# Expert 1 moves from its own code into the expert loop on three engines

### What does this kernel compute?

```python
def routed_moe(h, w_router, b_router, w_gate_up, b_gate_up, w_down, b_down):
    ...
    top_val, top_idx = lax.top_k(logits, TOP_K)          # 4 of 32 experts
    gates = jax.nn.softmax(top_val, axis=-1)
    ...
    def expert_block(args):
        e, tok, g = args
        xb = xt[tok]
        gu = xb @ w_gate_up[e] + b_gate_up[e]            # 1024 -> 2048
        x_glu = jnp.minimum(gu[:, :D_FF], SWIGLU_LIMIT)
        x_lin = jnp.clip(gu[:, D_FF:], -SWIGLU_LIMIT, SWIGLU_LIMIT)
        act = x_glu * jax.nn.sigmoid(SWIGLU_ALPHA * x_glu) * (x_lin + 1)
        y = act @ w_down[e] + b_down[e]                  # 1024 -> 1024
        return y * g[:, None].astype(y.dtype)
    ...
```

### Which lines change?

`turns` gets an argument that says how many experts at the start have code of their own. TensorE, ScalarE and VectorE use its default of 1: expert 0 alone, experts 1 to 30 in the loop, expert 31 alone. SyncE, whose loads of expert 1 differ from those of later experts, keeps 2. The bodies of the experts aren't changed; what distinguishes expert 0 and expert 31 in them (`first == 0`, `first == EXPERTS - 1`) is as it was.

```diff
-        def turns(eng, body):
-
-            body(0, 0)
-            body(1, 0)
-            with eng.Fori(0, EXPERTS - 3) as group:
-                body(2, group)
+        def turns(eng, body, alone=1):
+
+            for e in range(alone):
+                body(e, 0)
+            with eng.Fori(0, EXPERTS - 1 - alone) as group:
+                body(alone, group)
             body(EXPERTS - 1, 0)
...
-            turns(sp, load_expert)
+            turns(sp, load_expert, alone=2)
```

### What did one profiled run look like?

The page is one execution under the profiler, slowest core; times in us unless marked ns, Lnnn a source line. Parts: engine busy times, 40 slices in busy tenths (PEclk is TensorE's granted clock), DMA queues, the critical chain, the costliest instruction groups (busy, mean ns, idle before and its releaser), DMA issues.

```text
span 1338.9 us, 17492 instructions
## 1 busy us (share of the span) xinstructions
PE 1209.8 (90%) x6806; PEld 530.2 (40%) x6811; DVE 327.6 (24%) x648; ACT 144.0 (11%) x274; POOL 42.7 (3%) x33
## 2 busy tenths in 40 slices
PE   5599999988897999798999988999998888989997
PEld 2256878843332333333333333333333232333332
DVE  4745755442110211111111110211111111211111
ACT  2012143021000100000100010100100000000000
POOL 2600000011000000000000000000000000000000
PEclk9799999997798999998999998999999999999999
DMA  9933866783176999996999999999999999999997
GB/s 323 350 135 126 279 231 246 280 332 142 74 254 223 420 418 419 415 371 255 419 419 416 417 417 418 355 372 420 418 419 418 418 419 416 417 417 418 418 418 290
DMA packets 100360, 462.87 MB, mean 346 GB/s; under 512 B 8122, under 2 KB 9174, under 8 KB 67458
## 3 DMA queue, kind: packets, MB, share of 16 engines
q1 hardware_dynamic: 98368, 460.14, 86.2%
q10 hardware_dynamic: 1810, 1.38, 0.3%
q0 software_dynamic: 144, 0.79, 0.2%
HBM read 461.23 MB, written 1.05 MB: 345 GB/s over the span
## 4 chain that ended last, share of the span: by engine, by line
PE 58%; DMA 26%; SPq 7%; DVE 5%; issue 3%; ACT 1%; DVEq 0%; ACTq 0%
DMA ring<-in_w_gate_up 24%; PE ps L1375 22%; PE ps L1403 11%; PE ps L1091 10%; SPq L400 6%; PE ps L1164 3%; PE ps L1342 2%; PE ps L1424 2%; PE ps L1194 2%; DMA ring<-in_w_ada 2%; DVE modacc L724 1%; PE ps L1366 1%; PE ps L1386 1%; ACT work L654 1%; PE ps L1101 1%
## 5 line engine op out<-in xcount | busy, mean ns | idle before, releaser
L1375 PE MATMUL ps<-ring,featT 128*64 128x512 f32 x2224 | 507.5, 604 | 35.4 <-DMA ring<-in_w_gate_up 34.4
L1375 PEld LDWEIGHTS ps<-ring,featT 128*64 128x64 f32 x2224 | 154.4, 138 | 371.7 <-issue 259.5
L1403 PE MATMUL ps<-ring,work 128*64 128x512 f32 x992 | 223.8, 595 | 13.1 <-ACT work L654 13.1
L970 DVE TENSOR_SCALAR featT<-ps 128x512 f32<-128x512 f32 x35 | 24.2, 692 | 533.9 <-PE ps L1375 533.6
L1403 PEld LDWEIGHTS ps<-ring,work 128*64 128x64 f32 x992 | 70.1, 137 | 144.0 <-issue 124.2
L1091 PE MATMUL ps<-featT,ring 128*128 128x256 f32 x480 | 107.1, 381 | 0.0
L650 ACT ACTIVATE featT<-featT 128x512 f32<-128x512 f32 x35 | 22.1, 632 | 780.0 <-DVE featT L970 780.0
L1091 PEld LDWEIGHTS ps<-featT,ring 128*128 128x128 f32 x480 | 90.0, 190 | 14.0 <-issue 1.5
L984 DVE TENSOR_TENSOR work<-ps,g_row 128x512 f32<-128x512 f32 x32 | 22.1, 692 | 264.8 <-PE ps L1403 264.8
L724 DVE SCALAR_TENSOR_TENSOR modacc<-ring,vec,modacc 128x512 f32<-128x512 f32 x72 | 67.5, 937 | 2.3
L1342 PEld LDWEIGHTS ps<-a_row,modacc 128*128 128x128 bf16 x1120 | 50.9, 100 | 38.5 <-issue 30.8
(11 more groups left out here) (200 smaller groups left out, 669.3 us busy)
## 6 DMA issues: line engine op xcount, KB each, us to landing
ring<-in_w_gate_up SPq DMA_DIRECT2D x254, 1024.0 KB, 18.8
ring<-in_w_down SPq DMA_DIRECT2D x123, 1024.0 KB, 22.1
ring<-in_w_ada SPq DMA_DIRECT2D x12, 2048.0 KB, 10.4
ring<-in_w_in SPq DMA_DIRECT2D x10, 2048.0 KB, 8.2
ring<-in_w_o SPq DMA_DIRECT2D x2, 2048.0 KB, 10.9
ov<-in_w_down SPq DMA_DIRECT2D x4, 1024.0 KB, 12.0
ring<-in_w_conv_out SPq DMA_DIRECT2D x1, 2048.0 KB, 7.8
ring<-in_w_attn_out SPq DMA_DIRECT2D x1, 2048.0 KB, 8.1
```

The source lines that it names most:

```text
L970: dve.tensor_scalar(glu, ps[:, banks[0], :], LIMIT, None, ALU.min).then_inc(sems["glu_ready"], 1)
L1375: ins = pe.matmul(ps[64 * j:64 * j + 64, bank, :], src[:, k * SLOTS:(k + 1) * SLOTS], w[:, o:o + BANK], start=False, stop=(k == KC - 1), s ...
L1403: ins = pe.matmul(ps[64 * j:64 * j + 64, bank, :], src[:, k * P + half * SLOTS:k * P + (half + 1) * SLOTS], w[:, c % 2, j * BANK:(j + 1) * ...
```

### How long did it take before?

| what | value |
|---|---|
| time, median of 3 runs (lowest to highest) | 1343.18 us (1336.9 to 1344.72) |
| profiled execution: its own time, and its span | 1340.6 us, 1338.9 us |
| TensorE busy | 1209.8 us, 90% |
| VectorE, ScalarE busy | 327.6 us, 144.0 us |
| mean DMA rate over the span | 346 GB/s |
| instruction queue of the DMA (q8) | 30 packets, 0.49 MB |

### What was expected?

The prediction took the steady state to be bound by loading the experts' weights. From 1343.2 us it subtracted 8 us at expert 7, counting nothing for the wait behind expert 1, giving 1335.2; it predicted 1335 us, range 1328 to 1343.

### Faster or slower?

Run time went down by 1.2%.

The kernel with the change took 1324.68 us (median of 4 runs, 1322.25 to 1327.93), the kernel before, with one more run beside it, 1342.19 us (median of 4). The ratio is 0.9877, with a 95% interval of 0.9856 to 0.9898: faster by 1.2%, some 16.5 us (13.7 to 19.3); the two medians lie 17.5 us apart. The profiled execution's span is 1320.6 us, where before's was 1338.9 us.

What follows compares the result with a forecast made beforehand.

Steps and rivals of the forecast that it cites:

- the wait behind expert 1: TensorE's 6.75 us wait for code behind expert 1: it stays, perhaps shrinking by 1 to 2 us, not counted in the sum.
- Expert 7 becomes like expert 15: Around expert 7 in the loop: with the long branch already run by expert 1, it takes 8.0 us less.
- the compared stretch: From the preceding expert's down projection end to the successor's gate-up matmuls end: expert 7 takes 81.85 us, expert 15 73.86.
- The premise: In TensorE's loop: code of both branches stays resident once each has run, read from expert 15's path; basis for 8.0 us.
- the weights' transfers carry the saving to the end: Steady state: TensorE time lost while the ring is full delays transfers equally, so all 8.0 us at expert 7 count.
- The strongest counter-case: Expert 1 in the loop fetches code a second time, costing another 5.08 us; expert 7 keeps its waits; 1348 us.
- The chance of 0.90: Whole kernel: chance 0.90 of a time within 1%, against 0.07 for faster and 0.03 for slower by over 1%.

### Why was the prediction wrong?

**The main cause of the gain is that TensorE no longer waits for code at expert 7.** The long branch (more than 64 tokens) is taken by experts 1, 7 and 15. As long as expert 1 had a copy of its own, TensorE waited for code three times: 6.75 us behind expert 1, at the first turn of the loop; 2.57 us going into expert 7, which was the first to run the loop's long branch (it sat idle for 5.19 us there, but the first 2.6 of them would have gone to VectorE's one-hot anyway); and 5.08 us coming out of it. With expert 1 in the loop one of the three is left, of 4.77 us behind expert 1, and between 540 and 640 us the six transfers of the instruction queue are gone. From expert 6 to expert 9 that makes 10.5 us: 2.40 going in (2.79 us of idle time are left, all until VectorE's one-hot), 5.08 coming out, 2.16 in the matmuls behind that wait, which had run at a lower clock, and 0.90 in the gate-up of expert 6.

Four kernels show it. With the change on TensorE alone the kernel took 1326.93 us (ratio 0.9904), with the change on ScalarE and VectorE alone 1341.09 us (0.9996), where the kernel before took 1342.09. With expert 1 sent down the short branch in the new kernel, waits of 2.16 and 4.94 us and six transfers were back at expert 7. With expert 2 of the old kernel sent down the long branch, expert 7 was free of them, and expert 6 to expert 9 took 111.63 us for 120.50. So it is the first run of the long branch inside the loop that costs, and the change lets expert 1 be that first run. There it costs less than at expert 7: behind expert 1 TensorE had waited for code before too, and ahead of expert 1's gather the new kernel sits idle for 2.56 us, until VectorE's one-hot is there, as the old one did for 2.27. Why no wait for code shows there, no run isolates.

This is the mechanism that was predicted, and its sum was too small: 8.0 us forecast, some 16.5 measured, 1324.68 us where the range ended at 1328. The step that failed is the sizing of two terms, each 2.5 us too small: the wait behind expert 1, put at nothing, and expert 7, put at 8.0. Together they are 5.0 of the 8.5 us that the forecast was short.

- *The wait behind expert 1 stays and perhaps shrinks by 1 to 2 us, left out of the sum:* it shrank from 6.75 to 4.77 us, and no reason had been given for putting it at nothing. From expert 1 to expert 3 the profile is 3.8 us shorter (84.79 for 88.58), 2.0 of it in the wait. The other 1.8 us lie in expert 1's own bias and gate-up matmuls, and they aren't the change's: these took 30.4 us before and 28.5 after, but 28.5 also with expert 2 of the old kernel lengthened, whose TensorE program is the old one. With TensorE's part alone, where these matmuls took 30.5 us, the stretch is 2.5 us shorter (86.06), and this is the better measure of the term. The wait went with four packets of the instruction queue before and two after; why fewer came was not tried.
- *Expert 7 becomes like expert 15, 8.0 us less:* the mechanism held, the size was short by 2.5, for 10.5 us were measured (120.50 and 109.97 us from expert 6 to expert 9). The 8.0 came from comparing the times of experts 7 and 15, and the yardstick was disturbed itself: expert 15's gate-up matmuls took 27.47 us in the chain of waits, those of expert 7 before and after 25.78, which is 1.7 us. Another 0.9 us lay ahead of the compared stretch, in the gate-up of expert 6: with its bias matmuls it took 15.24 us before, 0.56 of them idle for weights, and 14.34 after. The premise, that the code of both branches stays once each has run, held only from the second long expert on: the short branch had run just before the first one, and coming out of it had to wait for code all the same.
- *That the weights' transfers carry the saving to the end:* held. From expert 9 to the end the old profile takes 692.5 us, the new one 692.6.
- *What is left over:* 10.5 and 2.5 are 13.0 us, a little under the interval of 13.7 to 19.3, and close to the 12.9 us that TensorE's part alone gave by its ratio. What the remaining 3.5 of the 16.5 us are is open: the part of ScalarE and VectorE is worth at most 2.8 us by its interval. Of the 4.06 us by which expert 1 starts earlier in the new profile nothing is shown to be the change's: its bias matmuls start at 359.44 us before, 355.38 after, 360.60 with the change on TensorE alone, 358.50 on the two others alone, and 356.82 in the old kernel with expert 2 lengthened. Some 2.3 us of the difference is the clock: the 32 down matmuls of expert 0, the same work each time, take 9.69 us before and 8.40 after (9.81 with TensorE's part alone, 8.49 with the others' part alone), and the gather behind them 2.6 and 1.6. In 340 to 350 us the granted clock was 0.52 before, nearly all at the 1.2 GHz level, and 0.76 after, with TensorE busy for the whole 10 us in both. Why the clock rises earlier in some of them was not tried.
- *The strongest counter-case, that the way through expert 1 fetches code twice and the kernel slows to 1348 us:* didn't happen. Expert 1 to expert 2 takes 56.52 us, where it took 60.13, and expert 7 lost its waits.

On the code itself the Trainium skill's page "Runtime: NRT & Kernel Launch", section "Instruction fetch mechanics", says that a taken branch whose target is out of reach forces a DMA fetch before execution goes on. This case agrees: each of the waits of about 5 us lies in a stretch with packets on the instruction queue (before, two in 612 to 620 us around the wait of 5.08), and where the packets are gone, as in 540 to 640 us of the new kernel, so are the waits. The same section of the Trainium skill says that code comes in blocks of 16 KiB; the profile's 30 packets with 0.49 MB before, and 21 with 0.34 MB after, are 16 KB each.

The chance of 0.90 for a change of less than 1% went with the sum. The waits that the profile called issue were read rightly as waits for code; only one of the two places where they shrank was counted.

### What carries over to other kernels?

When a rare branch in a hardware loop waits for code at its first run, look for an earlier turn that takes the same branch and whether it runs from a copy of its own; here, run in the loop, it kept the later turns free of waits for code. Take off such a wait what another engine would have cost anyway: of 5.19 us ahead of a gather 2.6 were VectorE's. And count with it what follows: here the 5.08 us of idle time coming out of the branch brought 2.2 us more in the matmuls behind it (15.39 and 1.06 us for 13.73 and 0.56), and the weights' transfers that stood still meanwhile were never made up. Before an instance is taken as the clean case of a sum, compare its own parts with those of the instance that it is to replace; expert 15 was 1.7 us off.

### What did the runs show of the hardware?

Once both branches had run in the loop, TensorE kept them: in the kernel after, the stretch from 410 to 1270 us, which holds experts 2 to 29 with two long ones among them, has a single packet on the instruction queue, the end of the fetch behind expert 1. The kernel before has eleven in the same stretch. The queues of that stretch, first before and then after:

```profile
q8 instruction: 11, 0.18, 0.1%
```

```profile
q8 instruction: 1, 0.02, 0.0%
```

One pass through the long branch is 654 instructions of work (326 matmuls and 328 weight loads in 546.94 to 602.10 us of the kernel after), without the short branch and the inner loop that lie in the same loop body. Section "Instruction fetch mechanics" of the Trainium skill's page "Runtime: NRT & Kernel Launch" also speaks of a window of two pages of 256 instructions; by that, expert 7 and expert 15 would have had to fetch code in the kernel after, and the traces show that they did not, so for TensorE the measurement decides for a larger reach. The same section of the Trainium skill gives TensorE room for 2048 instructions; no run here shows where its reach ends.

Coming out of a first run of the long branch costs too: 5.08 us before, 4.94 us where expert 1 was on the short branch and 5.02 us where expert 2 was on the long one. In the first two cases the short branch had been run by the very expert before the long one, and still two packets came (in 612 to 620 us, and in 576 to 582 us). That what was fetched for the long branch pushed the short one out fits this, but no run isolates it, and why it then stays for good after that is open.
